# Moving distance, rate and mixing work in the front half of a hybrid attention and pooling layer

**Trace summary.** How to read it: one execution, slowest core, us unless ns; L and a number is a source line. 1 busy time by engine, 2 the same in 40 slices (tenths; PEclk the granted TensorE clock), 3 DMA queues, 4 the chain that set the end, 5 groups by cost and what they waited for, 6 DMA issues and landing times.

```text
span 150.7 us, 2193 instructions; the slowest of 8 cores (149.1 to 150.7 us)
## 1 busy us (share of the span) xinstructions
PE 140.6 (93%) x668; PEld 109.4 (73%) x668; DVE 114.1 (76%) x116; ACT 108.5 (72%) x134; POOL 14.2 (9%) x29
## 2 busy tenths in 40 slices
PE   5479999999899899999999999999999999999992
PEld 1033499777676677888888888888888888888892
DVE  0047689458568979999989959959959777974971
ACT  3053697849979997969998697697689669666700
POOL 6000060782000000400000000000000000000000
PEclk9978999999999999999999999999999999999999
DMA  3999999999999999999999999999999999987003
GB/s 92 228 309 292 340 356 327 346 348 325 347 348 344 346 331 348 354 330 333 294 322 311 335 335 357 341 339 333 359 339 346 348 333 348 338 251 233 24 14 125
DMA packets 8218, 45.46 MB, mean 302 GB/s; under 512 B 912, under 2 KB 1168, under 8 KB 4112
## 3 DMA queue, kind: packets, MB, share of 16 engines
q1 hardware_dynamic: 8208, 45.34, 90.1%
HBM read 44.81 MB, written 0.52 MB: 301 GB/s over the span
## 4 chain that ended last, share of the span: by engine, by line
PE 78%; DMA 7%; DVE 6%; ACT 4%; issue 3%; SPq 1%; DVEq 0%; ACTq 0%
PE bank L752 23%; PE bank L754 23%; PE bank L753 22%; DMA lead_s<-lead 7%; PE bank L936 2%; DVE low L537 2%; ACT high L357 1%; DVE s_max L623 1%; PE bank L789 1%; PE bank L788 1%; PE bank L823 1%; DVE x_gain L551 1%; PE bank L843 1%; PE bank L857 1%; ACT x_hi L369 1%
## 5 line engine op out<-in xcount | busy, mean ns | idle before, releaser
L537 DVE TENSOR_TENSOR low<-raw,high 128x2048 fp32r<-128x2048 f32 (+2 forms) x46 | 84.5, 1870 | 11.7 <-ACT high L357 11.5
L357 ACT ACTIVATE high<-raw 128x2048 fp32r<-128x2048 f32 (+2 forms) x46 | 70.9, 1577 | 5.7 <-DMA raw<-w 5.5
L752 PE MATMUL bank<-high,x1T_hi 128*128 128x512 f32 x64 | 25.9, 405 | 0.1
L752 PE MATMUL bank<-high,hT_hi 128*128 128x512 f32 (+1 forms) x68 | 25.7, 378 | 0.0
L754 PE MATMUL bank<-high,hT_lo 128*128 128x512 f32 (+1 forms) x68 | 25.6, 377 | 0.0
L753 PE MATMUL bank<-low,hT_hi 128*128 128x512 f32 (+1 forms) x68 | 25.6, 376 | 0.0
L754 PE MATMUL bank<-high,x1T_lo 128*128 128x512 f32 x64 | 25.0, 391 | 0.0
L753 PE MATMUL bank<-low,x1T_hi 128*128 128x512 f32 x64 | 24.9, 389 | 0.0
L752 PEld LDWEIGHTS bank<-high,hT_hi 128*128 128x128 f32 x68 | 12.8, 188 | 2.3
L753 PEld LDWEIGHTS bank<-low,hT_hi 128*128 128x128 f32 x68 | 12.8, 188 | 2.3
L754 PEld LDWEIGHTS bank<-high,hT_lo 128*128 128x128 f32 x68 | 12.8, 188 | 2.4
(11 more groups left out here) (117 smaller groups left out, 161.3 us busy)
## 6 DMA issues: line engine op xcount, KB each, us to landing
raw<-w SPq DMA_DIRECT2D x32, 1024.0 KB, 11.4
raw<-w SPq DMA_DIRECT2D x12, 512.0 KB, 9.9
lead_s<-lead SPq DMA_DIRECT2D x3, 704.0 KB, 10.6
raw<-w SPq DMA_DIRECT2D x4, 256.0 KB, 13.6
lead_s<-lead SPq DMA_DIRECT2D x1, 721.0 KB, 6.6
x_tok<-x SPq DMA_DIRECT2D x1, 512.0 KB, 26.4
tables_s<-tables SPq DMA_DIRECT2D x1, 480.0 KB, 16.6
y<-x SPq DMA_DIRECT2D x1, 256.0 KB, 2.1
```

What stands on the lines that cost most here:

```text
L357: nc.scalar.activation(hi_of(i), raw_of(i), ACT.Copy).then_inc(w_hi, 1)
L537: nc.vector.tensor_tensor(out=lo_of(i), in0=raw_of(i), in1=hi_of(i).bitcast(F32), op=ALU.subtract).then_inc(w_lo, 1)
L752: nc.tensor.matmul(out, a_hi, b_hi, start=first, stop=False)
```

**Old kernel.**

| | before |
|---|---|
| median of 3 runs | 152.37 us |
| profiled execution, own time | 152.4 us |
| its span, slowest core (5) | 150.7 us |
| spans of all cores | 149.1 to 150.7 us |
| TensorE busy | 140.6 us, 93% |
| VectorE busy | 114.1 us, 76% |
| ScalarE busy | 108.5 us, 72% |
| GpSimd busy | 14.2 us, 9% |
| share of TensorE in the chain that ended last | 78% |
| HBM read | 44.81 MB |

**Computes.**

```
h = rms_norm(x, norm1_g)
[u | q | k | v] = h @ w_in                       # u: 512, q: 8 heads of 64, k, v: 2 heads of 64
a[g] = (trailing_mean(u[g], w_g) - u[g]) @ pool_w[g] * pool_scale     # windows 2, 4, 8, 16
q, k = rms_norm(q), rms_norm(k)
s = q @ k.T / 8 - slope * |i - j|                # a chunk of 64 sees itself and the chunk before
m = max(max(s), sink)
p = exp(s - m) / (sum(exp(s - m)) + exp(sink - m))
b = p @ v
x = x + concat(a, b) @ w_out
x = x + square(relu(rms_norm(x, norm2_g) @ w_up)) @ w_down            # hidden width 4096
```

**Modification.** One table of 480 KB becomes two: `early` (distances and rates, 192 KB), which is transferred ahead of the first P piece, and `tables` (halo band and mixing matrices, 288 KB), now behind the last P piece. ScalarE scales the first group's distances ahead of piece 8. GpSimd takes the first two steps of the band ahead of the key's inverse root. ScalarE computes the exponentials of both groups in a row, ahead of the copy of `u_own`, and copies `pT(0)` ahead of the second half of piece 12, `pT(1)` ahead of `u_halo`, and the attention output ahead of the pooled one. VectorE takes the low part of the first half of piece 12 ahead of `softmax_tail(0)`. TensorE takes the attention product ahead of the halo product, and the mixing in the middle of the first output piece.

```diff
             for j in range(LEADS):
                 sp.dma_start(lead[j], lead_d[j]).then_inc(lead_in[j], 16)
-            for i in range(LEADS, FRONT - 1):
+            for i in range(LEADS, FRONT):
+                if i == AT["P", 0, 0]:
+                    sp.dma_start(early, early_d).then_inc(early_in, 16)
                 load_piece(i)
             sp.dma_start(tables, tables_d).then_inc(tables_in, 16)
-            for i in range(FRONT - 1, FIRST_MLP):
+            for i in range(FRONT, FIRST_MLP):
                 load_piece(i)
...
             inverse_root(q_var, q_r, 8, q_var_ready, q_r_ready)
-            inverse_root(k_var, k_r, 4, k_var_ready, k_r_ready)
-
-            pool.wait_ge(tables_in, 16)
+
+            pool.wait_ge(early_in, 16)
             for g, w in enumerate(WINDOWS):
                 nc.gpsimd.tensor_scalar(out=band[:, g, :], in0=rate, scalar1=1.0 / w, scalar2=None,
                                         op0=ALU.max).then_inc(band_steps, 1)
             pool.wait_ge(band_steps, GROUPS)
             nc.gpsimd.affine_select(out=band, in_=band, compare_op=ALU.is_ge, fill=0.0, base=0,
                                     pattern=[[0, GROUPS], [1, P]], channel_multiplier=-1).then_inc(band_steps, 1)
+            inverse_root(k_var, k_r, 4, k_var_ready, k_r_ready)
...
             def scale_distances(s):
 
-                sc.wait_ge(tables_in, 16)
+                sc.wait_ge(early_in, 16)
...
             halo_high()
+            scale_distances(0)
             high_part(8)
             high_part(9)
             high_part(10)
             square_k()
             copy_values()
-            scale_distances(0)
             scale_distances(1)
             copy_qT()
             high_part(11)
             copy_kT()
             half_high(12, 0)
             exponentials(0)
+            exponentials(1)
             copy_u_own()
-            exponentials(1)
+            copy_pT(0)
             half_high(12, 1)
-            copy_pT(0)
+            copy_pT(1)
             copy_u_halo()
-            copy_pT(1)
             half_high(13, 0)
+            b_high()
             copy_pooled()
-            b_high()
             a_high()
             half_high(13, 1)
...
             softmax_head(0)
             softmax_head(1)
+            half_low(12, 0)
             softmax_tail(0)
-            half_low(12, 0)
             softmax_tail(1)
...
                 if (half, dh) == (1, 0):
                     pe.wait_ge(b_hi, 1)
                     for n in range(4):
+                        if n in between:
+                            between[n]()
                         if n % 2 == 0:
                             pe.wait_ge(half_lo[i], n // 2 + 1)
...
             transpose_probs(1)
+            attend()
             pool_halo()
-            attend()
-            mix()
-            project_out(1, 0)
+            project_out(1, 0, {2: mix})
             project_out(0, 0)
```

More of the change, by code:

```diff
@@ L77, in lead_words @@
     return X_WORDS + 2 * BANK + (0 if j else N_COLS)
-T_DIST, T_RATE, T_HALO = 0, 2 * P, 3 * P
-T_MAP = T_HALO + GROUPS * HALO
+E_DIST, E_RATE, EARLY_WORDS = 0, 2 * P, 3 * P
+T_HALO, T_MAP = 0, GROUPS * HALO
 T_WORDS = T_MAP + GROUPS * P
@@ L110, in build_program @@
     w_d = dram("w", [OFFSETS[-1]])
+    early_d = dram("early", [P, EARLY_WORDS])
     tables_d = dram("tables", [P, T_WORDS])
@@ L172, in build_program @@
         band = place("band", [P, GROUPS, P])
+        early = place("early_s", [P, EARLY_WORDS])
+        dist = early[:, E_DIST:E_RATE].rearrange("p (c j) -> p c j", c=2)
+        rate = early[:, E_RATE:EARLY_WORDS]
         tables = place("tables_s", [P, T_WORDS])
-        dist = tables[:, T_DIST:T_RATE].rearrange("p (c j) -> p c j", c=2)
-        rate = tables[:, T_RATE:T_HALO]
         band_halo = tables[:, T_HALO:T_MAP].rearrange("p (g n) -> p g n", g=GROUPS)
@@ L207, in build_program @@
         w_in = [sem(f"w_in{i}") for i in range(RAW)]
-        tables_in, x_tok_in = sem("tables_in"), sem("x_tok_in")
+        early_in, tables_in, x_tok_in = sem("early_in"), sem("tables_in"), sem("x_tok_in")
         stored = sem("stored")
@@ L1091 @@
             [quarters[j], q_pieces[j]] + ([] if j else [cols]), axis=1)) for j in range(LEADS)}
-        tables = np.concatenate([dist[first].reshape(P, 2 * P), np.broadcast_to(rate[first], (P, TOK)),
-                                 halo[first].reshape(P, GROUPS * HALO),
+        early = np.concatenate([dist[first].reshape(P, 2 * P), np.broadcast_to(rate[first], (P, TOK))], axis=1)
+        tables = np.concatenate([halo[first].reshape(P, GROUPS * HALO),
                                  pool_w.transpose(1, 0, 2).reshape(P, GROUPS * P)], axis=1)
@@ L1096 @@
             **leads, "x": np.ascontiguousarray(x[c * TOK:(c + 1) * TOK]), "w": weights,
-            "tables": np.ascontiguousarray(tables, np.float32)})
+            "early": np.ascontiguousarray(early, np.float32), "tables": np.ascontiguousarray(tables, np.float32)})
     result = run_bass_kernel_spmd(build_program(), maps, core_ids=list(range(CORES)))
```

**Estimate beforehand.** The bound was taken to be the order in which ScalarE and VectorE hand TensorE operands; 0.8 + 1.0 - 0.2 = 1.6 us on 152.4 gave 154.0, set at 153.7 us for small pauses, range 152.0 to 154.9.

**Effect.** Run time went up by 1.7%.

The changed kernel takes 155.03 us, the median of 4 runs, beside 152.23 us for the kernel before: 1.0166 times the time before, with a 95% interval of 1.0112 to 1.0220. It is slower by some 2.5 us. Runs like the one of 171.18 us among its four, with one die at a lower clock, are left out of this ratio and of all later ones; the means of the others are 154.94 and 152.41 us. The times of the experiments come from three chips, and the kernel before is not equally fast on them, so each ratio is against the kernel before on the same chip.

A forecast was written before the change was run, and what follows sets the result against it.

The forecast's parts named there:

- small pauses: Pauses that may hide part of the shift; the forecast was set at 153.7 us instead of 154.0 at full carry.
- within 1%: Outcome class for the kernel's time against before, chance 0.51; slower by over 1% had 0.42, faster 0.07.
- TensorE is dense behind the front, so a delay stays: TensorE runs almost without a pause from about 18 us to the end, so the 1.6 us delay stays.
- The chain on ScalarE behind the mixing sets that piece: Third output piece's low part follows ScalarE's mixed-channel copies at 43.09, last half piece, first full output piece from 45.05.
- wait of 0.90 us ahead of the third piece: TensorE's visible loss ahead of the third output piece, waiting for its low part; claimed to grow instead of vanishing.
- The early transfer, taken as 0.1 to 0.2 us: The 192 KB of distances and rates ahead of P delay its pieces a little, 0.1 to 0.2 us.
- free stretch as slack: Distances, rates and the band move into stretches where ScalarE, GpSimd and VectorE had slack.
- The half piece ahead of the normalization, taken as 0.8 us: On VectorE, 1.22 us ahead of the first normalization, less some 0.4 won back; transpose at 35.95 about 0.8 us later.
- gain from GpSimd's absence: VectorE's small softmax steps may win back some 0.4 us once GpSimd no longer works beside them.
- Attention and halo product "in either order": On TensorE behind own pooling, last halo projection and second transpose; both products follow in either order, with no term given.
- Mixing behind four matmuls, 1.0 us less 0.2: Mixing, at 41.83 before, falls behind four first-output-piece matmuls, 1.0 us; copies start about 0.8 + 1.0 - 0.2 = 1.6 later.

**Why the prediction was right in direction, and short in two terms.**

**The main cause.** The change is slower, by 1.0166 times (1.0112 to 1.0220), because it starts the channel mixing later, and everything up to the third output piece hangs on the mixing in series: copies of the mixed channels on ScalarE, split of the next pieces, their low parts on VectorE. On core 0, at full clock in both kernels, the mixing came 2.55 us later and the third output piece 2.44, counted from a product early in the kernel, and from there to the end the kernels took 101.1 and 101.0 us. In every variant that was run it is 7.68 to 7.80 us from the mixing to that piece at full clock.

A little over half of the 2.44 us comes from two steps just ahead of the mixing: the halo product put behind attention, and the mixing put inside the first output piece. With those two put back in the changed kernel, with their copies, the time fell from 1.0079 to 1.0015 of the kernel before, all on one chip; the median span of a core gave back 1.10 of the 1.50 us that the change costs there, and the way from the key transpose to the third output piece became 1.3 us shorter on every core. Those two alone in the kernel before gave 1.0056 on that chip and moved the third output piece by 1.26 us. The rest, 1.13 us up to the second transpose of the probabilities, comes from the steps further ahead: the early table, the early band and the half piece.

**The forecast.** It was 153.7 us, the sum 0.8 + 1.0 - 0.2 = 1.6 us less a little for small pauses. The measured 155.03 us lie at the upper edge of the range (1.0166 times the first 152.37 us are 154.9), and "within 1%", which had the largest chance, did not come. No such pauses took anything back: the loss reached the end whole.

**TensorE is dense behind the front, so a delay stays.** Right: 101.1 and 101.0 us behind the third output piece.

**The chain on ScalarE behind the mixing sets that piece.** Right, and the strongest step: it named the right series of waits. Of the wait of 0.90 us ahead of the third piece I wrote that it grows; it stayed at 0.90. The second output piece needs the mixed channels too and came later as well, behind a new wait of 0.88 us of its own.

**The early transfer, taken as 0.1 to 0.2 us.** The table of distances and rates, 192 KB, now comes ahead of P, the weights of the projection of u. This is the first short term, and it was not even in the sum. The key transpose came 0.65 us later on core 0, 0.3 to 1.0 on the eight cores. Most of it goes with the 192 KB ahead of P: VectorE splits P ahead of the key's sum of squares, and that sum came 0.91 us later on core 0, 0.65 by the median of the cores. An estimate from the 303 to 336 GB/s that the trace of the kernel before shows on core 0 between 8 and 24 us would have been 0.6 us for 192 KB. With the early table the key transpose came anywhere from 10.7 to 13.3 us after the same early product, with the one table in its old place mostly at 10.7, at most at 11.45. The table alone was not moved, so this part is read from the traces and not shown by a run of its own.

The smaller part is GpSimd. I had booked its free stretch as slack, and it was not: on core 1 the band's first steps took 4.35 us beside VectorE's subtractions instead of 3.10, and on six of the eight cores VectorE's two key variances took 0.81 us instead of 0.36. With the key's inverse root put back ahead of the band the variances took 0.36 us again and the transpose came 0.28 us earlier (median of the cores), but the attention product no earlier, as the band then ran beside the softmax.

The Trainium skill, GPSIMD Engine Reference, section "Key points", says that GpSimd shares its interfaces to SBUF with VectorE and contends, among others, with VectorE instructions that have two SBUF inputs. By that rule, the trace agrees: the subtractions are such instructions, and the 4.35 us beside them stand against 3.10.

**The half piece ahead of the normalization, taken as 0.8 us.** VectorE now takes the low part of half a weight piece, 1.23 us, ahead of the normalization that the first transpose of the probabilities needs. The way from the key transpose to the second transpose of the probabilities became 0.48 us longer, on top of the late key norm. The gain from GpSimd's absence was real (VectorE's small softmax steps took 0.16 us where they had taken up to 0.45). Putting the normalization back first won only 0.3 us, since the pooling product of own tokens then waited 0.44 us for the copy of u, moved behind the second group's exponentials.

**Attention and halo product "in either order".** This step failed, and it is the second short term: put at nothing, it was 1.25 us. The order of two ready products of 1 us each seems free, but the mixing depends only on the halo product. Behind attention the halo product starts 1.01 us later, and as the attention product waits for another copy, 0.84 us of waiting instead of 0.60, a further 0.24. In the old order attention filled the time in which ScalarE copied the pooled result.

**Mixing behind four matmuls, 1.0 us less 0.2.** The mixing now stands inside the first output piece, behind four of its matmuls. Right in kind, but not a term that can be added to the others; for the 0.2 taken off no row was named. Alone in the kernel before it moved the third output piece by 1.96 us (1.0179 in time), because the output piece itself then waits 0.99 us for the attention copy. In the changed kernel, where the halo product is late already, putting it back ahead won only about 0.2 us, because mixing then waited 0.84 us for the pooled copy. So its 0.8 us and the missed 1.25 us overlap: two holds in series, each of which hides the other. The sum of 1.6 us has the right sign by the right chain, but it is made of two terms too large beside two too small, and that it stood within 1 us of the 2.44 is partly luck.

**What stays open.** On two of the three chips the kernel before took 154.5 to 154.8 us instead of 152.6, with a median core of 151.4 to 151.7 us instead of 150.1, and on the one of them where the changed kernel ran, the change costs less. No trace of the kernel before was taken on them, so where it loses that time was not seen. It may also be why the 1.26 us that the trace shows for the two steps in the kernel before came out as 0.55 us by the median core, and why the halo product's place alone moved the third output piece by 1.05 to 1.19 us without showing in the time (1.0011, 0.9978 to 1.0044).

**What to carry to other kernels.**

Before two ready steps on the bound engine change places, ask which of them something else waits for, and put the one at the head of the longest chain across engines first; the other then fills the wait for its copy. A step that fills a wait is worth more than its length: moved away, it leaves the wait open and comes late itself. Idle time on GpSimd wasn't free either while VectorE was busy (0.36 became 0.81 us), and bytes put ahead of a transfer that something waits for are worth their time at the measured rate. Lastly, an undone part that gains nothing doesn't show that it costs nothing, as a second part in series may hide it; do each part alone in the old kernel as well.

**What the runs showed of the hardware.**

In the changed kernel the granted clock fell on one core of eight in the stretch where TensorE had more pauses; three others show a fall between 6 and 18 us, before that stretch. On the slowest core of the changed kernel (windows between 35 and 46 us: stretch, its length, busy us and instructions of each engine, granted clock, DMA):

```profile
35.00:40.00 5.00, 3.30 (x22) 2.67 (x23) 3.15 (x8) 3.28 (x8) 0.00 (x0) 1.00 0.99 344
...
42.00:46.00 4.00, 3.93 (x15) 3.49 (x15) 1.26 (x2) 0.82 (x2) 0.00 (x0) 0.57 1.01 352
```

From 42 to 46 us the mean granted clock is 0.57, so most of it is the lower level, 1.2 GHz. In the 5 us up to 40 TensorE had been busy for 3.30; its longest pauses were 0.86 and 0.84 us. The other seven had the same pauses there (0.85 to 0.87 us at the first) and kept the full clock; core 6, in the same 5 us, was busy for 3.49. The mixing took 1.91 us instead of 1.05, and the third output piece on this core lies at 35.65 us instead of 33.91: 1.7 us more, of which 0.2 are a later key transpose. But the third output piece came late on the other seven cores too, at 33.58 to 34.24 us where the kernel before has 31.40 to 31.89, so the fall does not carry the result. The Trainium skill, TensorE: Matmul & The Clock Gate, section "What's actually happening", puts the two levels at 1.2 and 2.4 GHz and ties the lower one to TensorE's idleness. The trace agrees on the levels as far as a granted clock of 0.57 beside 1.00 can show, and it shows the fall here without any single long pause.
